# Second norm of a decoder block made as token rows, one token tile at a time, with the router in four column tiles

## What was changed

The second modulation's shift and gain are kept as rows (`h2row`) over all partitions; two loads bring their share of `b_ada`, one that of `g_pre_ffn`. The modulated second norm `h2` is made in rows by VectorE, half a row at a time, for one token tile and then the other; the half rows' squares are shared between ScalarE and VectorE. The three bfloat16 parts are made from these rows, so that the turning back goes. TensorE turns `h2` into columns by halves, and ScalarE copies them out of PSUM. The router has its weights as the loaded operand: four column tiles of 32 each sum two of the eight width tiles, and a product with `pick1` (stacked identities) adds the four and turns the logits back to token rows. The second biases come after the first gather, in two row tiles of 32 partitions, one for each half of the width.

```diff
-        b2 = sb("b2", [E, D])
+        b2 = sb("b2", [2 * E, COLS])
...
-        combT = sb("combT", [E, T])
+        combT = sb("combT", [2 * E, T])
...
+        h2 = mg
+        h2row = hT[:, :, :].rearrange("p k t -> p (k t)").rearrange("p (a d) -> p a d", a=2)
...
+        mT = g_flat[:, 0:KD * T].rearrange("p (k t) -> p k t", k=KD)
+        h2T = mT
...
+                if n == 8:
+                    sp.wait_ge(hT_lo_ready, 4)
+                    for r in range(2):
+                        sp.dma_start(h2row[:, r, :], A["b_ada"][:, (3 + r) * D:(4 + r) * D].broadcast_to((P, D))
+                                     ).then_inc(h2row_loaded, 16)
...
-            pe.wait_ge(n2_ready, NT)
-            for j in range(4):
-                turn(xn, n2_turned, j, 4 + j)
-
-            pe.wait_ge(h2T_ready, KD)
+            def route(tt):
+                b = 4 + 2 * tt
+                tokens = slice(tt * P, (tt + 1) * P)
+                for half in range(2):
+                    pe.wait_ge(h2_made, 2 * tt + half + 1)
+                    for kk in range(KH):
+                        k = half * KH + kk
+                        last = nc.tensor.transpose(bank(b + half)[:, kk * P:(kk + 1) * P],
+                                                   h2[:, tt, k * P:(k + 1) * P], ident)
+                    last.then_inc(h2_turned, 1)
+                pe.wait_ge(h2T_ready, 2 * tt + 2)
+                for turn_ in range(KD // 4):
+                    for tile in range(4):
+                        k = turn_ * 4 + tile
+                        last = nc.tensor.matmul(bank(b)[tile * E:(tile + 1) * E, 0:P], wr[:, k, :], h2T[:, k, tokens],
+                                                start=(turn_ == 0), stop=(turn_ == KD // 4 - 1))
+                last.then_inc(routed, 1)
+                pe.wait_ge(tiles_copied, tt + 1)
+                nc.tensor.matmul(bank(b)[:, P:P + E], by_tile[:, tt, :], pick1[:, :], start=True, stop=True
+                                 ).then_inc(logits_done, 1)
+
+            pe.wait_ge(tables_ready, 1)
             for tt in range(NT):
-                last = product(bank(4)[:, tt * E:(tt + 1) * E], lambda k: hT[:, k, tt * P:(tt + 1) * P],
-                               lambda k: wr[:, k, :], KD)
-            last.then_inc(logits_done, 1)
...
-            pe.wait_ge(mask_ready, 1)
+                route(tt)
+
+
+            pe.wait_ge(mask_ready, NT)
...
-                last = nc.tensor.transpose(bank(4)[0:E, tt * P:(tt + 1) * P], comb[:, tt, :], ident)
+                for half in range(2):
+                    last = nc.tensor.matmul(bank(4)[half * E:(half + 1) * E, tt * P:(tt + 1) * P], comb[:, tt, :], ident,
+                                            start=True, stop=True)
             last.then_inc(comb_turned, 1)
 
-            def second_biases(tt):
-                pe.wait_ge(h2_rest, 2 * (tt + 1))
-                for half in range(2):
-                    nc.tensor.matmul(bank(2 * tt + half)[:, :], combT[:, tt * P:(tt + 1) * P],
-                                     b2[:, half * COLS:(half + 1) * COLS], start=True, stop=False,
-                                     skip_group_check=True)
-
-            pe.wait_ge(combT_ready, 1)
-            pe.wait_ge(b2_loaded, 16)
-            second_biases(0)
             pe.wait_ge(onehot_ready, 1)
             for half in range(2):
-                pe.wait_ge(h2_ready, 2 * (half + 1))
+                pe.wait_ge(h2_ready, NT * 2)
                 last = gather(6, half)
             last.then_inc(gathered, 1)
-            second_biases(1)
+
+            def second_biases(tt):
+                for half in range(2):
+                    own = slice(half * E, (half + 1) * E)
+                    nc.tensor.matmul(bank(2 * tt + half)[:, :], combT[own, tt * P:(tt + 1) * P], b2[own, :],
+                                     start=True, stop=False, skip_group_check=True)
+
+            pe.wait_ge(combT_ready, 1)
+            pe.wait_ge(b2_loaded, 32)
+            pe.wait_ge(mixed_ready, 2 * NT)
+            for tt in range(NT):
+                second_biases(tt)
...
+            def out_square(i):
                 act.wait_ge(out_done, i + 1)
                 nc.scalar.activation(squares[:, i, :], bank(i)[:, :], ACT.Square,
                                      accum_out=out_ss[:, i:i + 1]).then_inc(out_squared, 1)
-            act.dma_start(b2[:, :], A["b_exp2"][0]).then_inc(b2_loaded, 16)
-            act.wait_ge(mask_ready, 1)
+
+            def x2_square(tt):
+                act.wait_ge(x2_half, tt + 1)
+                nc.scalar.activation(squares[:, 2 * tt, :], x[:, tt, 0:COLS], ACT.Square,
+                                     accum_out=st[:, 4 + tt:5 + tt]).then_inc(x2_squared, 1)
+
+            def first_part(tt, half):
+                own = slice(half * COLS, (half + 1) * COLS)
+                act.wait_ge(h2_made, 2 * tt + half + 1)
+                copy(hp[:, 0, tt, own], h2[:, tt, own]).then_inc(h2_part1, 1)
+
+            def second_part(tt, half):
+                act.wait_ge(h2_rest, 2 * tt + half + 1)
+                copy(hp[:, 1, tt, half * COLS:(half + 1) * COLS], h2_rests[:, half, :]).then_inc(h2_part2, 1)
+
+            def turned_h2(tt, half):
+                act.wait_ge(h2_turned, 2 * tt + half + 1)
+                copy(h2T[:, half * KH:(half + 1) * KH, tt * P:(tt + 1) * P],
+                     bank(4 + 2 * tt + half)[:, :].rearrange("p (k t) -> p k t", k=KH)).then_inc(h2T_ready, 1)
+
+            def tiles(tt):
+                act.wait_ge(routed, tt + 1)
+                copy(by_tile[:, tt, :], bank(4 + 2 * tt)[:, 0:P]).then_inc(tiles_copied, 1)
+
+            out_square(0)
+            out_square(1)
+            x2_square(0)
+            out_square(2)
+            first_part(0, 0)
+            first_part(0, 1)
+            second_part(0, 0)
+            second_part(0, 1)
+            out_square(3)
+            turned_h2(0, 0)
+            turned_h2(0, 1)
+            tiles(0)
+            x2_square(1)
+            first_part(1, 0)
+            turned_h2(1, 0)
+            first_part(1, 1)
+            turned_h2(1, 1)
+            tiles(1)
+            second_part(1, 0)
+            second_part(1, 1)
             for tt in range(NT):
+                act.wait_ge(mask_ready, tt + 1)
                 nc.scalar.activation(ex[:, tt, :], logit[:, tt, 0:E], ACT.Exp,
                                      bias=negtop[:, tt:tt + 1]).then_inc(ex_ready, 1)
...
+            act.wait_ge(comb_turned, 1)
+            copy(combT[:, :], bank(4)[0:2 * E, 0:T]).then_inc(combT_ready, 1)
...
-                    j = b - ADA_COLS2[0]
-                    row_to_columns(src, mod2[:, 4 * j:4 * j + 4]).then_inc(fill_dve, 1)
-                    dve.wait_ge(fill_dve, i + 1 - FILL_ACT)
+                    r, half = divmod(b - ADA_COLS2[0], 2)
+                    own = slice(half * COLS, (half + 1) * COLS)
+                    row = h2row[:, r, own]
+                    dve.wait_ge(h2row_loaded, 32)
+                    if r == 0:
+                        nc.vector.tensor_tensor(row, src[:, :], row, ALU.add).then_inc(fill_dve, 1)
+                    else:
+                        dve.wait_ge(gpf_loaded, 16)
+                        step(nc.vector.tensor_tensor(row, src[:, :], row, ALU.add))
+                        nc.vector.scalar_tensor_tensor(row, row, 1.0, gpf[:, own], ALU.add, ALU.mult
+                                                       ).then_inc(fill_dve, 1)
...
-            modulation(2, mod2[:, :], R_BADA + 3 * KD, R_GPF)
...
+            step(nc.vector.memset(logit[:, :, E:E + 8], SENTINEL))
+            step(nc.vector.memset(ones[:, :], 1.0))
+
+            def halves():
+                return ((half, slice(half * COLS, (half + 1) * COLS)) for half in range(2))
+
+            def gated(tt):
+                for half, own in halves():
                     dve.wait_ge(out_squared, 2 * tt + half + 1)
-                    step(nc.vector.tensor_tensor(mixed[:, tt, own], bank(2 * tt + half), gt[:, 0, own], ALU.mult))
+                    nc.vector.tensor_tensor(mixed[:, tt, own], bank(2 * tt + half), gt[:, 0, own], ALU.mult
+                                            ).then_inc(mixed_ready, 1)
+
+            def new_rows(tt):
                 step(nc.vector.tensor_tensor(st[:, 2 + tt:3 + tt], out_ss[:, 2 * tt:2 * tt + 1],
                                              out_ss[:, 2 * tt + 1:2 * tt + 2], ALU.add))
                 inverse_rms(st[:, 2 + tt:3 + tt], D, EPS)
-                step(nc.vector.scalar_tensor_tensor(x[:, tt, :], mixed[:, tt, :], st[:, 2 + tt:3 + tt], x[:, tt, :],
-                                                    ALU.mult, ALU.add))
-                step(nc.vector.tensor_tensor_reduce(junk[:, :], x[:, tt, :], x[:, tt, :], 1.0, 0.0,
-                                                    ALU.mult, ALU.add, st[:, 4 + tt:5 + tt]))
+                dve.wait_ge(mixed_ready, 2 * tt + 2)
+                for half, own in halves():
```

(131 more changed lines are left out.)

1 line of the change is left out of this document (removed).

## The program it belongs to

```python
mixed = (gate_a * y_a + gate_b * y_b) @ w_out
x = x + gt1 * _rmsnorm(mixed, g_post_mix)          # sh1, sc1, gt1, sh2, sc2, gt2 = silu(c) @ w_ada + b_ada
h = _rmsnorm(x, g_pre_ffn) * (1.0 + sc2) + sh2     # the second norm
f = _moe(h, ...)
x = x + gt2 * _rmsnorm(f, g_post_ffn)

def _moe(h, w_router, b_router, w1, b1, w2, b2):   # 32 experts, each token uses 4
    logits = h @ w_router + b_router
    top_v, top_i = lax.top_k(logits, 4)
    comb = einsum(softmax(top_v), one_hot(top_i))  # (tokens, 32)
    for e in range(32):
        a = _clamped_swiglu(h @ w1[e] + b1[e])
        y = y + comb[:, e:e + 1] * (a @ w2[e] + b2[e])
```

## Baseline

| | |
|---|---|
| median of 3 runs | 1445.39 us (1442.53 to 1445.81) |
| the profiled execution: its time, its span | 1444.83 us, 1443.0 us |
| PE busy | 1325.7 us (92%) |
| DVE busy, ACT busy | 355.7 us (25%), 302.0 us (21%) |
| DMA, mean over the span | 325 GB/s |
| `PE ps L750` (expert products) on the chain that ended last | 24% of the span |
| `SPq L452` (queue of the weight loads), `DMA ring<-in_w_exp_dram` on it | 28%, 13% |

### Profiler output for the unedited kernel

The page is one execution under the profiler, slowest core; times in us unless marked ns, Lnnn a source line. Parts: engine busy times, 40 slices in busy tenths (PEclk is TensorE's granted clock), DMA queues, the critical chain, the costliest instruction groups (busy, mean ns, idle before and its releaser), DMA issues.

```text
span 1443.0 us, 20096 instructions
## 1 busy us (share of the span) xinstructions
PE 1325.7 (92%) x7465; PEld 574.0 (40%) x7466; DVE 355.7 (25%) x924; ACT 302.0 (21%) x626; POOL 27.9 (2%) x18
## 2 busy tenths in 40 slices
PE   6899999896999998898899999999988988988996
PEld 3587764553533332232333333333322323223332
DVE  3864643525311111111111111111111111111112
ACT  0345531510212111111111121121111111111111
POOL 0510000000000000000000000000000000000000
PEclk9899999898799999999999999999999999999998
DMA  9855447663059999999989978699999999999794
GB/s 330 270 194 185 141 172 271 231 235 120 1 212 410 409 410 409 410 409 410 409 349 358 410 296 332 228 409 410 409 410 409 410 409 410 409 410 409 297 410 171
DMA packets 137391, 468.75 MB, mean 325 GB/s; under 512 B 8909, under 2 KB 9498, under 8 KB 137146
## 3 DMA queue, kind: packets, MB, share of 16 engines
q1 hardware_dynamic: 137034, 467.29, 83.7%
q10 hardware_dynamic: 336, 1.18, 0.3%
HBM read 467.40 MB, written 1.05 MB: 325 GB/s over the span
## 4 chain that ended last, share of the span: by engine, by line
PE 50%; SPq 29%; DMA 13%; DVE 3%; issue 3%; ACT 1%; DVEq 0%; ACTq 0%
SPq L452 28%; PE ps L750 24%; DMA ring<-in_w_exp_dram 13%; PE ps L542 6%; PE pss L542 4%; PE pss L558 2%; PE pss L780 2%; PE pss L559 2%; PE pss L560 2%; PE ps L742 2%; PE ps L558 1%; PE ps L560 1%; PE ps L559 1%; PE ps L772 1%; DVE p_lo L1129 1%
## 5 line engine op out<-in xcount | busy, mean ns | idle before, releaser
L750 PE MATMUL ps<-ring,xe 128*64 128x512 f32 x2368 | 546.5, 598 | 37.7 <-DMA ring<-in_w_exp_dram 37.1
L750 PEld LDWEIGHTS ps<-ring,xe 128*64 128x64 f32 x2368 | 157.4, 136 | 365.2 <-issue 244.3
L750 PE MATMUL ps<-ring,aT 128*64 128x512 f32 x1184 | 273.7, 598 | 24.2 <-DMA ring<-in_w_exp_dram 23.7
L1426 DVE TENSOR_SCALAR zg<-ps 128x256 f32<-128x256 f32 x74 | 31.4, 425 | 846.4 <-PE ps L750 846.4
L750 PEld LDWEIGHTS ps<-ring,aT 128*64 128x64 f32 x1184 | 80.0, 136 | 184.3 <-issue 146.0
L1004 ACT ACTIVATE sg<-zg 128x256 f32<-128x256 f32 x74 | 30.8, 417 | 392.9 <-DVE zg L1426 392.9
L1129 DVE TENSOR_TENSOR p_lo<-ring,p_hi 128x1024 fp32r<-128x1024 f32 x52 | 78.7, 1529 | 53.0 <-ACT p_hi L869 52.8
L869 ACT ACTIVATE aT<-ps 128x256 f32<-128x256 f32 x74 | 28.3, 383 | 279.0 <-PE ps L772 279.0
L780 PE MATMUL pss<-ye,selT 64*128 64x512 f32 x304 | 75.5, 615 | 0.8 <-ACT ye L1025 0.8
L869 ACT ACTIVATE p_hi<-ring 128x1024 fp32r<-128x1024 f32 x52 | 54.5, 1057 | 70.9 <-PE pss L560 55.0
L558 PE MATMUL pss<-p_hi,hT_hi 128*128 128x512 f32 x144 | 59.2, 411 | 8.7 <-DVE p_lo L1129 4.7
(11 more groups left out here) (216 smaller groups left out, 910.9 us busy)
## 6 DMA issues: line engine op xcount, KB each, us to landing
ring<-in_w_exp_dram SPq DMA_DIRECT2D x384, 1024.0 KB, 18.2
ring<-in_w_ada_dram SPq DMA_DIRECT2D x12, 2048.0 KB, 7.9
ring<-in_w_in_dram SPq DMA_DIRECT2D x11, 2048.0 KB, 8.2
ring<-in_w_proj_a_dram SPq DMA_DIRECT2D x2, 2048.0 KB, 7.6
ring<-in_w_out_dram SPq DMA_DIRECT2D x2, 2048.0 KB, 8.5
ring<-in_w_proj_b_dram SPq DMA_DIRECT2D x1, 2048.0 KB, 7.4
x<-in_x_dram SPq DMA_DIRECT2D x2, 512.0 KB, 9.8
gt<-in_b_ada_dram SPq DMA_DIRECT2D x2, 512.0 KB, 11.1
```

Of the source, the lines that this page charges most:

```text
L750: last = nc.tensor.matmul(bank(b)[tile * SLOTS:(tile + 1) * SLOTS, :], lhs, rhs[:, cols + tile * COLS:cols + (tile + 1) * COLS], start=sta ...
L1426: nc.vector.tensor_scalar(zg[:, :], z[:, 0:COLS:2], LIMIT, None, ALU.min).then_inc(gate_ready, 1)
```

## Timing with the edit

Run time went down by 0.52%.

The changed kernel takes 1437.05 us (median of 5 runs, 1435.94 to 1437.88) against 1444.79 us beside it: ratio 0.9948, with a 95% interval from 0.9934 to 0.9963, 7.7 us less. The profiled execution's span is 1434.0 us, before 1443.0; it is the fastest of the five (1435.94 us), so the traces lie 1.3 us further apart than the medians.

What follows compares the result with a forecast made beforehand. Only latency was taken to count, on one chain from output projection to first item. Shorter links, less longer biases, start that item 9.5 us earlier, and the end moves with it: 1436.0 us, between 1431.0 and 1441.5.

Steps and rivals of the forecast that it cites:

- A shorter stage moves the whole weight stream: Expert items: next weight loads need buffers that items free, so an earlier first item moves stream and end by as much.
- Column modulation and wide router leave the chain, row passes and a short router join it: Second norm and router: 3.72 us and most of 7.05 us leave; scaling passes add 2 us, last transposes to router 3.2.
- The selection was put at 361 us: Router's selection of experts: ready at 361 instead of 368 us, 7 us earlier.
- The gather was put at 367: Gather ahead of the first item: starts near 367 instead of 377.94 us, 11 us earlier.
- the first item was put at 28.2: First expert item: starts near 373 instead of 382.64 us, 9.5 us less.
- what stands behind it up to the logits: Behind the last half row: four transposes, a copy, eight short products, a copy and one product, some 3.2 us.
- The turning back held up the ranking by 1.4 us: Ahead of the ranking: the turning back, 3.65 us of work, delayed it by 1.4 us.
- All biases together take 3.5 to 4 us at the half clock: Behind the gather: all second biases together take about 3.5 to 4 us, against 2.03 us before.
- The full clock for the first item: First item's products: taken to run at full clock as before, 7.21 us; the half clock entered only as a risk.
- the clause on how it could fail: No gain, 1446 us: new rows 3 us late, half clock through first item (7.21 to 14 us), row loads delaying input projections.

## Looking back

### Why the prediction was right, and which terms missed

The forecast was 1436.0 us between 1431.0 and 1441.5, faster; 1437.05 us was measured, 7.7 us (0.5%) less than before.

**The main cause.** Between the output projection and the first expert item every engine waits for the one before it. With the second norm made in rows, that chain is shorter: the gather starts 22.9 us behind the projection instead of 33.2, and the sums of the first item, at the end of the stage, 38.9 instead of 45.1 us behind it, 6.1 us less. Another 1.6 us come from ahead of the stage. The rows alone, with the old router and the old biases, already gave 6.5 us, the 1.6 from ahead of the stage among them.

**A shorter stage moves the whole weight stream: right.** The transfers that the items free start 8.59 us earlier (402.19 against 410.78 us) and the span is 9.0 us shorter. In nine traces, of the changed kernel and of its variants, the change of these stretches gave the change of the time within 1.4 us.

**Column modulation and wide router leave the chain, row passes and a short router join it: right, each step about 1 us too cheap.** All of it is counted here from the read-out of the output projection's last square, 344.77 us before and 342.34 after. The selection was put at 361 us, 16.2 us behind it, and is ready at 359.7, which is 17.4. The gather was put at 367, 22.2 us behind it, and starts at 22.9; the first item was put at 28.2 and starts at 29.3. The last half row came at 12.1 us (11.7 by the forecast's terms), and what stands behind it up to the logits took 4.0 us where some 3.2 were put. So 8.6 us were won up to the first item, not 9.5.

**The turning back held up the ranking by 1.4 us: right.** Before, the selection was ready at 368.34 us and the turning back ended at 369.80. With sixteen such products put back behind the router of the changed kernel the ranking came about 2 us later and the gather 1.4.

**All biases together take 3.5 to 4 us at the half clock: right**, 3.71 us. That they had to leave the place ahead of the gather was right only together with the rows: put back in the changed kernel they cost 4.0 us, moved alone in the old kernel they won nothing (the gather's first half started 2.2 us earlier, but its second still waited for the last part, up to 33.1 us behind the projection) and the kernel became 3 us slower.

**The full clock for the first item: the term that missed.** The forecast let the items begin as before, at the full clock, and had the half clock only in the clause on how it could fail. The forecast also read the half clock as lasting up to 380 us in the old kernel; there it was back at 1.00 from 370.6 to 374.0 us and again from 380.8, 1.9 us ahead of the first item. After the change it reached 5 us into the item: the opening took 9.63 us instead of 7.21, so 2.4 of the 8.6 us won up to its start were lost. The granted clock was 0.50 from 346 to 376.5 us, with TensorE idle from 345.0 to 353.1 and busy without a pause in the last 11 us.

**The stretch ahead of the stage: not in the sum at all, so that the number came out well is in part luck.** The forecast counted nothing there. Without the second modulation's two steps on VectorE (0.41 us) TensorE waits 1.35 instead of 1.76 us for the first split weights of the attention projection, and the products behind it stay at 0.39 us a record instead of 0.63. From the transposes to the end of the output projection it takes 71.5 us in all seven traces without the steps and 73.1 in all three with them; putting them alone back into the changed kernel brought the 73.1 back. So 0.41 us of work cost 1.6. This gain of 1.6 us and the loss of 2.4 in the first item nearly cancel, which, with the stage itself 0.9 us too cheap in the sum, is why a forecast with neither came within 1.1 us. Nor is the 1.6 us a gain that stands by itself: with the two steps put back the kernel took 1434.64 us, less than without them, as the clock then returned earlier in the stage (below).

**What the column tiles of the router are worth here.** They shorten the way to the gather by 1.5 us, as intended, but with the wide router put back the kernel took 1434.24 us, faster than the whole change (9.8 against 7.7 us less than before, each beside the old kernel on its own chip): the clock was back 3 us behind the start of the gather instead of 11, the biases took 2.13 instead of 3.71 us and the opening 7.21. The turning products put back gave the same picture at 1433.57 us. Neither shows that fuller work makes the clock return earlier: with the two small steps put back 95 us further up, and nothing else, it returned just as early (1434.64 us), while products put into most of TensorE's waits did not bring it back (it fell at 358.5 us, in a stretch that had been left unfilled, and returned near 379). Shown is what the half clock costs, 1.6 us in the biases and 2.4 in the item.

**What moves the clock's return: open.** What decides between a return after 3 and one after 11 us of nearly unbroken work is not shown. Chance from one execution to the next is a rival that is not ruled out. Against it stands that the changed kernel in 14 runs never took less than 1435.94 us and that both its traces have the late return. For it stands that further up in the same two traces the clock fell behind a wait of 1.93 us in one and did not behind the same wait, of 1.95 us, in the other (it was low from 65.9 to 69.4 us in the one, from 73.1 to 76.4 in the other), and that the kernel with filled waits has runs in two groups 3 us apart (1434.3 to 1434.5 and 1437.3 to 1437.6). Each variant has only one trace, so what each edit did to the clock's return is seen once.

The Trainium skill's page "TensorE: Matmul & The Clock Gate" tells, in the section "Loop structure matters more than you think", of a wait of 8 us after which the products run cold. This case agrees: behind the 8.1 us without work the granted clock was 0.50. The same page of the Trainium skill says in its Part 4, on the PE-mode transpose, that the full clock does not engage for transposes. With sixteen of them put in, from 360.3 to 363.8 us, the clock was back at 364.6, while the ranking products ran, and stayed at 1.00 until 368.1; in the old kernel, which has them too, it was back 0.8 us behind their end, and in the seven traces without them not before the gather. No run here tells whether they or the products around them did it. The same page of the Trainium skill says in its Part 1, on the clock gate, that the number of cold products of one kernel varies from run to run. In the stage of the change the two traces of the changed kernel do not show it (11.3 and 11.6 us from the start of the gather), further up they do (low from 65.9 us in one, from 73.1 in the other).

### What to carry to other kernels

Where TensorE waits often, write the sum of the chain twice, once with each clock level, and look at the granted clock of the stretch behind the change too: here the clock's return moved the time by 4 us, a third to a half of what the rewritten stage won. When a change to such a stage ends, try its parts one by one again in the final kernel; the router in column tiles shortened its own link and the kernel was faster without it. Take more than one trace of a kernel before the clock's return is put down to an edit. Small steps of another engine ahead of a busy TensorE stretch are worth a look: 0.41 us of VectorE stood for 1.6 us up to the end of the next projection, though the kernel as a whole was faster with them.

### What was not expected of the hardware

- The full clock came back for the first item either about 3 us (2.7 to 3.1) or about 11 us (10.8 to 11.6) behind the start of the gather, nothing between, in ten traces; in the changed kernel TensorE was busy without a pause for 11.3 us at 0.50.
- A wait of 1.76 us ahead of the attention projection was followed by products at 0.63 us a record, one of 1.35 us by products at 0.39, in ten of ten traces. At another place a wait of 1.95 us was followed by products at 0.39.
- With 8 us of unread products in the long wait the clock stayed at 1.00 for 11 us and fell behind 3 us in which TensorE worked for 1.4 us with no wait over 0.73 us; seven short products in the waits behind that, with the engine busy for 4.5 of the next 5 us and all of the 7 after, did not bring it back before 379 us.
- In two traces of one kernel the products behind the same wait (1.93 and 1.95 us) ran at the half clock in one and at the full clock in the other.
